# Softmax denominators of dilated attention: weights summed over groups on GpSimd before one TensorE key sum per head

### Which function is being tuned?

```python
# each group: 128 own-block keys and 128 of the block before, dilated
logits = einsum('bnqrhd,bnkrhd->bnqrhk', qb, kband) * HEAD_DIM ** -0.5 + bias
lse = logsumexp(logits, -1)
p = exp(logits - lse[..., None])
o = einsum('bnqrhk,bnkrhd->bnqrhd', p, vband)
...
# over the groups
w = softmax(stack(lses, axis=2), axis=2)
o = einsum('btghd,btgh->bthd', stack(outs, axis=2), w)
return o @ w_o
```

### Which lines change?

- The two ones-matmuls of each bank are gone; a PSUM bank holds numerators only, and the copy and the adds into `acc` are half as wide.
- GpSimd adds the two key blocks' halves of `Pb` into a new buffer `psm` (128 keys by 2,080 tokens, float32) in token order: one operation a bank in group 2, two in groups 1 and 0. The last operation of group 0 writes bf16 into `psb`.
- For each chunk of 512 tokens (and the halo) of a head, TensorE multiplies `psb` by ones once, into one of the four banks that projections use; ScalarE's Ln reads it from PSUM, and Exp writes `psm`. The step "F" (this matmul and the reciprocal) moves behind the second part of the interleaved projections.
- `Pb` comes free for VectorE once both the values' matmuls and GpSimd's sum have read it.
- GpSimd's loads are issued in the common order of steps, between its sums, instead of unit by unit.

```diff
@@ values (TensorE)
-                    pv = pb[:].rearrange("p (s e q) -> p s e q", s=2, e=2)
-                    for e in range(2):
-                        ins = pe.matmul(ps[:, 256:512].rearrange("p (s q) -> p s q", s=2), ones_b[:], pv[:, :, e, :],
-                                        start=(e == 0), stop=(e == 1))
...
-                    for e in range(ne):
-                        ins = pe.matmul(ps[:, 256:288], ones_b[:], pb[:, e * 32:(e + 1) * 32], start=(e == 0), stop=(e == ne - 1))
@@ TensorE, step "F"
+            def denominators(slot, c):
+                n = CHUNKS[c][1]
+                ps = mm.take(("den", slot, c))
+                for w in mm.clear(("den", slot, c)):
+                    pe.wait_ge(*w)
+                pe.wait_ge(*p_sum.at((slot * 3 + 2, 2 * c + 1 if c < 4 else 8)))
+                pe.matmul(ps[:, :n], ones_b[:], sum_piece(slot, c)[:, :n], start=True, stop=True).then_inc(*mm.full.tick(("den", slot, c)))
@@ reciprocal (ScalarE)
-                act.wait_ge(*nd.dve.at((u, 2 * c + 1 if c < 4 else 8)))
-                act.activation(acc[:, 1, c0:c0 + n], acc[:, 1, c0:c0 + n], AF.Ln).then_inc(*ln_acc.tick((slot, c)))
+                key = ("den", slot, c)
+                act.wait_ge(*mm.full.at(key))
+                act.activation(psm[:, c0:c0 + n], mm.of(key)[:, :n], AF.Ln).then_inc(*mm.act.tick(key))
@@ weigh (VectorE)
                 if bi >= 2:
                     dve.wait_ge(*nd.full.at(((bi - 2) // 9, (bi - 2) % 9)))
+                    dve.wait_ge(*p_sum.at(((bi - 2) // 9, (bi - 2) % 9)))
@@ GpSimd
+            def sum_keys(u, j):
+                slot, g = units[u]
+                pb = Pb[(u * 9 + j) % 2]
...
+                pool.wait_ge(*p_done.at((u, j)))
+                if g == 2:
+                    if j == 0 and slot > 0:
+                        pool.wait_ge(*ot_done.at((slot - 1, 4)))
+                    if ne == 2:
+                        pool.tensor_tensor(tok, parts[0], parts[1], ALU.add).then_inc(*p_sum.tick((u, j)))
...
+                if j == 0:
+                    pool.wait_ge(*p_sum.at((u - 1, 8)))
+                pool.tensor_tensor(tok, tok, parts[0], ALU.add).then_inc(*half_sum.tick((u, j)))
+                pool.wait_ge(*half_sum.at((u, j)))
+                if g == 1:
+                    pool.tensor_tensor(tok, tok, parts[1], ALU.add).then_inc(*p_sum.tick((u, j)))
+                    return
+                c = j // 2
+                if j % 2 == 0 and (slot, c) != (0, 0) and (slot, c) != (0, 1):
+                    x = slot * 5 + c - 2
+                    pool.wait_ge(*mm.full.at(("den", x // 5, x % 5)))
...
+                pool.tensor_tensor(out, tok, parts[1], ALU.add).then_inc(*p_sum.tick((u, j)))
...
+            for step in ORDER:
+                if step[0] == "S":
+                    sum_keys(step[1], step[2])
...
+                elif step[0] == "v":
+                    if step[1] + 2 < 24 and step[2] == len(V_GROUPS[units[step[1]][1]]) - 1:
+                        load_unit(step[1] + 2)
+                elif step[0] == "mod" and 4 <= step[1] < 22:
+                    load_mod(step[1] + 2)
+                elif step[0] == "xt":
+                    load_keys(step[1] + 2)
+                elif step[0] == "xv":
+                    load_values(step[1] + 2)
```

More of the change, by code:

```diff
@@ L130, in unit_order @@
             order.append(("V", u - 1, 8))
+        order += chunk[(n + 1) // 2:]
         if g == 0 and j in (2, 4, 6, 8):
@@ L134, in unit_order @@
             order.append(("F", slot - 1, 4))
-        order += chunk[(n + 1) // 2:]
         if g == 0 and j in (3, 5, 7):
@@ L404, in emit @@
     csb = lo.alloc("csb", [128, KC, 1 + NS], BF16)
+    lo.off = lo.lo + 2048
+    psb = [lo.alloc(f"psb{i}", [128, 2, 512], BF16) for i in range(7)]
     lo.release(lo.lo)
@@ L407, in emit @@
     wq = [hi.alloc("wq0", [128, KC, 384], BF16)]
+    psb.append(hi.alloc("psb7", [128, 2, 512], BF16))
+    hi.off -= 2048
     KT = [hi.alloc("KT0", [128, SEQ], BF16)]
@@ L430, in emit @@
     Pb = [hi.alloc(f"Pb{i}", [128, 512], BF16) for i in range(2)]
-    acc = hi.alloc("acc", [128, 2, 2080], F32)
+    acc = hi.alloc("acc", [128, 2080], F32)
+    psm = hi.alloc("psm", [128, 2080], F32)
     hi.off = m_n1
@@ L566, in pair_tokens, with sum_piece @@
             t0 = 128 * a * r + res - 2048
-            return t[:, :, t0:t0 + 255 * r + 1:r].rearrange("p two (s q) -> p two s q", s=2)
-        return t[:, :, 0:2048].rearrange("p two (q res) -> p two res q", res=r)[:, :, res:res + 2, :]
+            return t[:, t0:t0 + 255 * r + 1:r].rearrange("p (s q) -> p s q", s=2)
+        return t[:, 0:2048].rearrange("p (q res) -> p res q", res=r)[:, res:res + 2, :]
     def halo_tokens(t, g):
-        return t[:, :, 2048:2080].rearrange("p two (q res) -> p two res q", res=GROUPS[g][1])
+        return t[:, 2048:2080].rearrange("p (q res) -> p res q", res=GROUPS[g][1])
+    def sum_piece(slot, c):
+        return psb[slot][:, c % 2]
     def kst_count(u):
@@ L608, in emit @@
         eb_exp, p_done, recip_done, ot_done = steps("eb_exp"), steps("p_done"), steps("recip_done"), steps("ot_done")
-        ln_acc = steps("ln_acc")
+        half_sum, p_sum = steps("half_sum"), steps("p_sum")
         s_out, kx_ld, vx_ld = steps("s_out", 16), loads("kx_ld", 2), loads("vx_ld", 2)
@@ L773, in values @@
                         for e in range(2):
-                            pe.matmul(ps[:, s * 128:(s + 1) * 128], vb[:, vidx(g, res, a - 1 + e), :],
+                            ins = pe.matmul(ps[:, s * 128:(s + 1) * 128], vb[:, vidx(g, res, a - 1 + e), :],
                                       pb[:, (s * 2 + e) * 128:(s * 2 + e + 1) * 128], start=(e == 0), stop=(e == 1))
-                    pv = pb[:].rearrange("p (s e q) -> p s e q", s=2, e=2)
-                    for e in range(2):
-                        ins = pe.matmul(ps[:, 256:512].rearrange("p (s q) -> p s q", s=2), ones_b[:], pv[:, :, e, :],
-                                        start=(e == 0), stop=(e == 1))
                 else:
@@ L784, in values @@
                         for e in range(ne):
-                            pe.matmul(ps[:, res * n:(res + 1) * n], vb[:, vidx(g, res, ah - e), :],
-                                      pb[:, e * 32 + res * n:e * 32 + (res + 1) * n], start=(e == 0), stop=(e == ne - 1))
-                    for e in range(ne):
-                        ins = pe.matmul(ps[:, 256:288], ones_b[:], pb[:, e * 32:(e + 1) * 32], start=(e == 0), stop=(e == ne - 1))
+                            ins = pe.matmul(ps[:, res * n:(res + 1) * n], vb[:, vidx(g, res, ah - e), :],
+                                            pb[:, e * 32 + res * n:e * 32 + (res + 1) * n], start=(e == 0), stop=(e == ne - 1))
                 ins.then_inc(*nd.full.tick((u, j)))
+            def denominators(slot, c):
[5 more added lines that the diff above has]
+                pe.matmul(ps[:, :n], ones_b[:], sum_piece(slot, c)[:, :n], start=True, stop=True).then_inc(*mm.full.tick(("den", slot, c)))
             def job_transpose(n):
@@ L849, in tensor_program @@
                     values(step[1], step[2])
+                elif step[0] == "F":
+                    denominators(step[1], step[2])
             for w in attention_end():
@@ L1155, in first_group @@
                 slot, g = units[u]
-                ps = nd.of((u, j))[:].rearrange("p (two x) -> p two x", two=2)
+                ps = nd.of((u, j))
                 act.wait_ge(*nd.full.at((u, j)))
@@ L1160, in first_group @@
                 if j < 8:
-                    act.activation(pair_tokens(acc, g, BANKS[g][j]), ps.rearrange("p two (s q) -> p two s q", s=2),
+                    act.activation(pair_tokens(acc, g, BANKS[g][j]), ps[:, 0:256].rearrange("p (s q) -> p s q", s=2),
                                    AF.Copy).then_inc(*nd.act.tick((u, j)))
                 else:
-                    act.activation(halo_tokens(acc, g), ps[:, :, 0:32].rearrange("p two (res q) -> p two res q", res=16),
+                    act.activation(halo_tokens(acc, g), ps[:, 0:32].rearrange("p (res q) -> p res q", res=16),
                                    AF.Copy).then_inc(*nd.act.tick((u, j)))
             def reciprocal(slot, c):
-                u = slot * 3 + 2
                 c0, n = CHUNKS[c]
-                act.wait_ge(*nd.dve.at((u, 2 * c + 1 if c < 4 else 8)))
-                act.activation(acc[:, 1, c0:c0 + n], acc[:, 1, c0:c0 + n], AF.Ln).then_inc(*ln_acc.tick((slot, c)))
-                act.wait_ge(*ln_acc.at((slot, c)))
-                act.activation(acc[:, 1, c0:c0 + n], acc[:, 1, c0:c0 + n], AF.Exp, scale=-1.0).then_inc(*recip_done.tick((slot, c)))
+                key = ("den", slot, c)
+                act.wait_ge(*mm.full.at(key))
+                act.activation(psm[:, c0:c0 + n], mm.of(key)[:, :n], AF.Ln).then_inc(*mm.act.tick(key))
+                act.wait_ge(*mm.act.at(key))
```

(60 more changed lines are left out.)

### What did one profiled run look like?

How to read it: one execution, slowest core, us unless ns; L and a number is a source line. 1 busy time by engine, 2 the same in 40 slices (tenths; PEclk the granted TensorE clock), 3 DMA queues, 4 the chain that set the end, 5 groups by cost and what they waited for, 6 DMA issues and landing times.

```text
span 2642.5 us, 52272 instructions; the slowest of 8 cores (2613.4 to 2642.5 us)
## 1 busy us (share of the span) xinstructions
PE 2299.7 (87%) x19243; PEld 1361.2 (52%) x19458; DVE 1039.0 (39%) x1601; ACT 1034.6 (39%) x2146; POOL 429.4 (16%) x439
## 2 busy tenths in 40 slices
PE   1569999999999999578999999976757699999997
PEld 1247676777777777433444444443434244444443
DVE  2813344546454554444321222166451652212222
ACT  1855444464554536235421332153353543212211
POOL 0000111111111111122101010054436001001100
PEclk9879999999999999689999999988878799999998
DMA  9566894444443444764564554543443315555643
GB/s 164 173 111 105 147 157 79 74 86 84 81 91 62 93 81 73 139 121 54 73 86 69 73 69 67 80 70 61 59 63 53 64 21 76 76 92 74 102 87 98
DMA packets 307716, 230.47 MB, mean 87 GB/s; under 512 B 56976, under 2 KB 282768, under 8 KB 307472
## 3 DMA queue, kind: packets, MB, share of 16 engines
q0 software_dynamic: 215536, 151.39, 42.6%
q1 hardware_dynamic: 91936, 75.74, 10.0%
HBM read 336.88 MB, written 33.02 MB: 140 GB/s over the span
## 4 chain that ended last, share of the span: by engine, by line
PE 72%; DMA 8%; issue 5%; DVE 5%; ACT 5%; SPq 4%; POOL 0%; DVEq 0%; another core or an unknown queue 0%; ACTq 0%; POOLq 0%
PE ps_b L913 22%; PE ps_b L936 11%; PE ps_b L728 10%; PE ps_b L702 9%; PE ps_b L688 6%; DMA wst<-w_mod 2%; SPq L2015 2%; DMA Kx<-ck 2%; PE ps_b L980 2%; ACT hT L1093 2%; PE ps_b L774 2%; PE ps_b L750 2%; PE ps_b L778 1%; SPq L2007 1%; DMA xstage<-xT 1%
## 5 line engine op out<-in xcount | busy, mean ns | idle before, releaser
L913 PE MATMUL ps_b<-hF,wg 128*128 128x512 bf16 x1371 | 331.2, 381 | 7.9 <-DMA wu<-w_up 3.8
L913 PE MATMUL ps_b<-hF,wu 128*128 128x512 bf16 x1372 | 331.4, 381 | 1.8
L728 PE MATMUL ps_b<-wq,hT 128*128 128x128 bf16 x4736 | 306.5, 224 | 4.3 <-ACT Vb L1143 3.3
L936 PE MATMUL ps_b<-aT,wd 128*128 128x512 bf16 x1378 | 304.7, 379 | 1.8
L1621 DVE TENSOR_TENSOR aT<-gsb,ps_b 128x512 bf16<-128x512 f32 x176 | 121.1, 688 | 461.9 <-PE ps_b L913 409.1
L728 PEld LDWEIGHTS ps_b<-wq,hT 128*128 128x128 bf16 x4736 | 293.0, 125 | 5.1 <-issue 4.5
L702 PE MATMUL ps_b<-hT,wq 128*128 128x512 bf16 (+1 forms) x1180 | 280.7, 380 | 7.3 <-ACT hT L1093 4.1
L1464 DVE TENSOR_TENSOR Pb<-Pf,Eb 128x512 bf16<-128x512 f32 x192 | 132.8, 692 | 288.6 <-ACT Pf L1152 286.9
L1282 ACT ACTIVATE gsb<-ps_b 128x512 f32<-128x512 f32 x176 | 105.1, 597 | 347.0 <-PE ps_b L913 346.8
L913 PEld LDWEIGHTS ps_b<-hF,wu 128*128 128x128 bf16 x1408 | 138.4, 98 | 168.2 <-issue 3.6
L936 PEld LDWEIGHTS ps_b<-aT,wd 128*128 128x128 bf16 x1408 | 136.4, 98 | 162.2
(11 more groups left out here) (199 smaller groups left out, 3018.8 us busy)
## 6 DMA issues: line engine op xcount, KB each, us to landing
wst<-w_mod POOLq DMA_DIRECT2D x24, 1024.0 KB, 14.7
wg<-w_gate POOLq DMA_DIRECT2D x44, 512.0 KB, 7.7
wu<-w_up POOLq DMA_DIRECT2D x44, 512.0 KB, 9.7
wd<-w_down POOLq DMA_DIRECT2D x32, 704.0 KB, 6.5
wq<-wqkv POOLq DMA_DIRECT2D x24, 768.0 KB, 8.2
xstage<-xT SPq DMA_DIRECT2D x16, 1024.0 KB, 9.6
Kx<-ck POOLq DMA_DIRECT2D x96, 128.0 KB, 4.5
Vx<-ck POOLq DMA_DIRECT2D x96, 128.0 KB, 3.7
```

Of the source, the lines that this page charges most:

```text
L728: ins = pe.matmul(ps[:, qi * 128:(qi + 1) * 128], hT[:, k, tlo:tlo + 127 * r + 1:r], wq[b][:, k, 256:384], start=(k == 0), stop=(k == KC - 1))
L913: ins = pe.matmul(ps[:], wt[:, k, j % 2 * 128:j % 2 * 128 + 128], hcols(hF, p)[:, k, :], start=(k == 0), stop=(k == KC - 1))
L936: ins = pe.matmul(ps[:], wd[q % 2][:, j, :], aT[:, j, p % 2 * 512:p % 2 * 512 + 512], start=(j == 0), stop=(j == NJ - 1))
```

### What were the times without the change?

| | |
|---|---|
| time, median of 3 runs | 2641.57 us (2636.07 to 2642.94) |
| profiled execution, slowest core (6) | 2642.5 us |
| spans of the 8 cores | 2613.4 to 2642.5 us |
| busy over the span: PE / DVE / ACT / POOL | 87% / 39% / 39% / 16% |
| mean granted TensorE clock, core 6 | 0.946 |
| denominator matmuls, 250 to 1250 us (L778) | x362, 70.8 us busy, mean 278 ns |
| TensorE's wait for `Kx<-ck` loads, 1000 to 1120 us | 21.5 us in 2 waits, the longest 17.6 us |

### What happened to the run time?

The edit hardly moved the run time (-0.3%).

| | before | after |
|---|---|---|
| time, median of 21 runs each | 2637.47 us | 2631.88 us |
| after / before | | 0.997 (95% interval 0.9958 to 0.9982) |
| profiled execution, slowest core | 2642.5 us | 2630.0 us |
| busy PE / DVE / ACT / POOL | 87 / 39 / 39 / 16% | 87 / 38 / 38 / 26% |

(The medians contain disturbed runs; the ratio is of undisturbed ones.) The kernel became 0.3% faster, about 8 us, where 32 us were forecast.

The account below looks back on a forecast made before the run. The prediction took TensorE to bound the attention stage (busy 148.6 of 150 us). About 36 us saved on TensorE, less 3 to 4 us given back, led to 2609 us, 1.2% faster, range 2597 to 2632 us.

Parts of the forecast that it names:

- Two ones-matmuls a bank take 0.22 us; 42 us are removed and 7 come back: TensorE, attention stage: 192 removed pairs at 0.22 us make 42 us, 32 new matmuls cost 7 us; about 36 us saved.
- GpSimd adds 256 elements in 0.6 to 1 us and keeps up: GpSimd's sums: 0.6 to 1 us an add, up to 2 us a bank, while a bank lasts about 3.9 us.
- The strongest case for slower: GpSimd's strided mixed-type add over 1.8 us; at 2.5 us VectorE waits for `Pb`, about 2800 us; slower by over 0.3%: 0.09.
- The last unit gives back 1 to 2 us four times: Last unit, no projections between its steps: each denominator waits for GpSimd, some 1 to 2 us four times.
- the stall on loads: Behind the last unit, TensorE 3.7 us busy of 20, DMA full: absorbs some of that unit's delay and gain; no size.
- Nearly full transfers, with loads queued behind sums, give back some 2 us: From 250 to 400 us transfers are nearly full and loads now queue behind GpSimd's sums: some 2 us given back.

### Why was the prediction wrong?

The forecast was 2609 us, 1.2% faster, with a range of 2597 to 2632 us; measured were 0.3% (ratio 0.997, interval 0.9958 to 0.9982), about 8 us. So 24 of the 32 us forecast did not come.

**Main cause: the load of a unit's qkv weights was put ahead of the modulation tiles in a stretch whose transfers are nearly full.** Modulation tiles are 1 MB weight tiles of `w_mod`, loaded by GpSimd beside the first two of eight heads (units 0 to 5 of 24). There the stage became 12.4 us longer (244.4 to 256.8 us, mean of 8 cores), where the removed matmuls should have made it 9.1 us shorter. On core 5 TensorE waited 17.5 us there for tiles of `w_mod`, and 1.9 us in the kernel before. With only the place of four such loads put back, behind two tiles each, the stretch fell to 245.2 us, the waits to 1.1 us, and the kernel from 0.997 to 0.992 of the one before, about 13 us. GpSimd's sums were all there in that run, so they were not what held these loads. With only the new order of loads and no other part of the change, the same stretch of the old kernel grew from 244.4 to 254.6 us. (Its whole time did not grow, 2639.5 and 2644.7 us beside 2641.6, as the stage began 4.1 us earlier and its last unit was 5.7 us shorter.) Both ways give 10 to 12 of the 21.5 us that the stretch lost, and about half of the 24 us.

- **Two ones-matmuls a bank take 0.22 us; 42 us are removed and 7 come back: right.** Over four heads of the middle, 21.7 us of them became 3.5 us, which is 36.4 us for the kernel, good to about 1 us. Reading starts, not the 278 ns that one instruction is busy, gave this term.
- **GpSimd adds 256 elements in 0.6 to 1 us and keeps up: right in the main.** The means were 0.68 to 0.73 us. VectorE still waited for it 10.4 us in four stops (core 5, 460 to 1040 us), where TensorE in turn waited little for `Pb` (2.2 us in two stops of the whole stage). The strongest case for slower, an add of over 1.8 us, did not come.
- **The last unit gives back 1 to 2 us four times: right in the wait, not in the sum.** TensorE waited 5.2 us in four stops for GpSimd's last sums, yet the unit took 36.1 us and 38.7 before; the wait for the samples' keys beside it was 16.8 us and not 21.1 on the same core. The forecast's own sum did not add up here: four times 1 to 2 us and 2 us for the transfers are 6 to 10 us, and 3 to 4 were taken off, the rest being left to the stall on loads without a size.
- **Nearly full transfers, with loads queued behind sums, give back some 2 us: this step failed.** The share of 0.97 from 250 to 400 us was seen, but no row stands behind the 2 us. The stretch lost 21.5 us, ten times that: 11.6 by the order of the loads, 5.1 by the bank of the next point, 4.8 by neither. It wasn't asked which load would now stand ahead of which: a tile issued 1 us behind a 768 KB load was used 14.2 us after its issue, with a stall of 5.4; with that load behind it, 10.1 us after, with none. And waits for the tiles would not have shown how tight the transfers were: TensorE's were 1.9 us in this stretch of the old kernel. With half of each tile's bytes left out the old kernel took 2618.6 us in place of 2641.6, its first two heads 233.7 in place of 244.4, and its first unit began 14 us earlier. Before that unit (core 5, 150 to 240 us) TensorE had waited 11.4 us for ScalarE's copies of V, which wait until earlier stores of V have landed; with the halved tiles it waited 1.0 us.
- **A term was missing: the denominators take one of the four PSUM banks that the projections go round.** VectorE empties them late; in one place its copy of K waited 5.30 us for an earlier store, and TensorE then 6.38 us for the bank. On core 5 TensorE's waits for such a bank were 14.0 us in 7 stops after the change, and 2.9 us in one before. With the denominators in the other two banks (and the qkv loads back in their place) these waits all but vanished, and the first two heads went from 245.2 to 240.1 us; but then the later units took 620.8 us for 616.5, with waits for VectorE's `acc` in the new banks, and the kernel stayed at 0.992. In the later heads the loss is small: 19.7 us came of 25.8.
- **Each wait costs more than its length.** Behind the 5.4 us stall the granted clock was 0.57, most of that window at 1.2 GHz and not 2.4, and eight matmuls took 546 ns each where the mean of their group is 376. The trace agrees with the Trainium skill, "TensorE: Matmul & The Clock Gate", section "What's actually happening": the array runs at half rate after it was idle, and at full rate again after it was busy (0.57, then 1.00 from 337 to 345 us).

That transfers run on the same 16 DMA engines, whichever engine started them, is what the Trainium skill states in "DMA: Bandwidth & Descriptors", section "Issuing engines are not separate DMA queues". The traces agree: with half of GpSimd's tile bytes left out of the old kernel, SyncE's stores of V took 1.6 us from issue to landing in place of 5.5 (medians, core 5, 150 to 240 us).

What stays open: some 4 us of the first two heads, which did not come even with the loads in the old order, half the tile bytes and the other banks (228.6 us against 233.7, where the matmuls alone would give 9.1), and for which GpSimd's sums were not ruled out; and how much of the later heads' 6.1 us is the denominators' bank and how much the later place of the denominators' step. Neither was run apart.

### What carries over to other kernels?

When an engine that only issued loads is given work, its loads are issued in a new order: list which load now stands ahead of which, and in a stretch whose DMA share is near 1 price that by bytes and not by today's waits for those loads, as full transfers can also show as waits for an engine that waits for its stores. To size such a stretch, halve its bytes once in the old kernel: if the time falls, the matmuls that you remove there may be worth little. Before a new user joins a ring of PSUM banks, look whether the engine that empties it runs late: here the wait only moved when the new user was given another ring.

### What was not expected of the hardware?

- GpSimd's add of 128x256 (float32 and bf16, or two bf16 operands in a head's first group), over all three token strides (1, 4, 16), took 0.68 to 0.73 us on average, beside 0.52 us of VectorE's add of the same size out of PSUM. VectorE's multiply into `Pb` went from 692 to 705 ns beside GpSimd's sums, 2%.
- The old kernel gained 23 us by 20 loads of half the size, though TensorE's waits for them between 200 and 1150 us had summed to 2.4 us on its slowest core. Some 14 of the 23 us came before the first unit, where TensorE's waits were for ScalarE and ScalarE's for its stores.
